# Modulation sums beside the feed-forwards: turned in 32x32 squares on VectorE and folded by four products a layer, in place of 128x128 turns on TensorE

## Chip, cores, metric

One core of one Trainium2 chip runs the whole program. The metric is device time in microseconds (us), the median over the runs; lower is better.

## What is computed

Six transformer layers on 256 tokens of 1024 channels (float32 throughout): four with a feed-forward, then two with 64 routed experts. Each layer is steered by modulation vectors of 6 x 1024 numbers: one condition vector times a 1024 x 6144 matrix.

```python
def first_block(x, c, ...):                      # 4 layers
    cond = jax.nn.silu(c)
    for i in range(DEPTH):
        mod = cond @ ada_w[i] + ada_b[i]
        sh_a, sc_a, g_a, sh_f, sc_f, g_f = jnp.split(mod, 6, axis=-1)
        h = modulate(rms_norm(x, norm_g[i, 0]), sh_a, sc_a)
...
        x = x + g_a[:, None, :] * rms_norm(y, norm_g[i, 1])
        h = modulate(rms_norm(x, norm_g[i, 2]), sh_f, sc_f)
        y = jnp.square(jax.nn.relu(h @ ffn_w1[i])) @ ffn_w2[i]
        x = x + g_f[:, None, :] * rms_norm(y, norm_g[i, 3])

def second_block(x, c, ctx, c_ctx, ...):         # 2 layers
    for l in range(DEPTH_2):
        mod = jax.nn.silu(c) @ w_mod[l] + b_mod[l]
        mod_c = jax.nn.silu(c_ctx) @ w_mod[l] + b_mod[l]
...
```

## The kernel before

Channels lie on the 128 partitions, tokens along the free dimension. All weights of the layers stream through `ring`, eight buffers of 1 MiB that SyncE refills in a fixed order as TensorE frees them.

**The two streams of a feed-forward.** `ffn` on TensorE has an up part (two turns of eight steps j; 32 matmul instructions a step at L1160, the very first step at L832 and L844 together with the norm) and a down part (two turns of two steps k; 128 instructions a step at L1179). In the up part ScalarE applies the relu out of PSUM (L1822, two buffers `f_r`, four PSUM banks) and VectorE squares it (L2353); the down part starts when all sixteen squares are there. After the down part comes the mean square of the result (`mean_square`, L858), its inverse root on ScalarE (L1666, L1667), and VectorE's closing pass (L2194, L2198), which also uses `gains`, made from the modulation vectors by `mods`.

**The modulation vectors, made beside it.** `mod_plan` cuts the 1024 x 6144 matrices into 72 jobs of 512 columns, 62 of which lie beside the feed-forwards. A job is two pieces of 1 MiB (half a job: 512 of the 1024 rows), loaded from `mod_stream` by GpSimd's queue (`mod_loads`, L2751) into the two halves of `mod_w`. VectorE multiplies each 128x512 chunk by one condition value per partition and adds up (`mod_piece`, L2028 for the first chunk, L2031 for the others, each waiting on the one before), so eight instructions ("steps") make a job with one condition vector (tables `mod`) and sixteen one with two (`mod2`, with two accumulators). `UP_WORK` and `down_pieces` say which pieces VectorE does in which step of the feed-forward; its order is fixed: in an up step the pieces, then the square, then what `mod_block` does for a finished job.

What is left is the sum over the 128 partitions of the accumulator, which must come out with columns on partitions. TensorE turns the accumulator in four 128x128 transposes (`mod_columns`, L789) into a PSUM bank, within its own order of products, waiting for VectorE's last step; VectorE sums along the free dimension (L2050) and adds the bias (L2058). Beside the feed-forwards these are 86 banks: 22, 20, 20 and 24 in layers 0 to 3, because a `mod2` job has two.

`mod_loads` asks for a job's first piece when four steps of the job before are left, and for its second four steps before the middle of the job itself:

```python
n = mod_steps(key, i, turn) + (half * m["steps"][i] // 2 - 4)
```

With eight-step jobs these are the points at which the half of `mod_w` becomes free. Behind the first half of a sixteen-step job, and for its own second piece, the request comes four steps later than that.

At the end of layer 3 `mods2` makes the scales and shifts of the last two layers in sixteen small VectorE instructions, most of them waiting on the one before.

Of the kernel before, what the change touches and what calls it, by code (L numbers as in the profile page):

```python
# [13 lines left out]
P = 128  # L14
D = 1024
DC = D // P
T = 256
# [33 lines left out]
NVEC = _at  # L51
TAB_W = 6 * P + 2 * T

# [36 lines left out]

def down_fill(l, k):

    return k * (1 + (3 if l < DEPTH - 1 else 2))


def up_done(l, j):
# [3 lines left out]
def up_blocks(l):  # L100
    return sum(len(up_done(l, j)) for j in range(8))


def up_fill(l, j):

    return j + (1 if l < DEPTH - 1 else 2) * sum(len(up_done(l, i)) for i in range(j))

# [9 lines left out]
def plan():  # L117
    order = {}
    for l in range(DEPTH):
# [25 lines left out]

        mod_banks = [6] if l < DEPTH - 1 else [6, 5]
        order["ffn_up", l] = Phase([b for j in range(8) for b in [j % 4] + mod_banks * len(up_done(l, j))], 8, 2)
        order["ffn_down", l] = Phase([0, 6, 2, 5, 1, 6, 2, 5] if l < DEPTH - 1 else [0, 6, 5, 1, 6, 5, 2, 4], 8, 2)
        order["norm", 4 * l + 3] = Phase([7], 0)
    for l in range(DEPTH_2):  # L150
        if l == 0:
# [32 lines left out]
def mod_plan():  # L184
# [30 lines left out]
    assert all(n == 12 for n in done.values())  # L215
    return out, piece


# [117 lines left out]
def build(nc, stream, mod_stream, vec_d, tab_d, x_d, ctx_d, pos_d, out_d, h2_d, ff_d):  # L336
    ctx = ExitStack()
    with ctx:
# [39 lines left out]
        ax_cos, ax_sin = tab[:, 3 * P:3 * P + T], tab[:, 3 * P + T:3 * P + 2 * T]  # L378
        tri, ones, count1 = (tab[:, i * P + 2 * T:(i + 1) * P + 2 * T] for i in range(3, 6))
        Y = YS[:, 0:DC * T].rearrange("p (c t) -> p c t", c=DC)  # L380
        SQ = YS[:, DC * T:2 * DC * T].rearrange("p (c t) -> p c t", c=DC)
# [32 lines left out]
        mod_step = sem("mod_step")  # L414
        mod_added = sem("mod_added")
        sq_dve = sem("sq_dve")
        sq_act = sem("sq_act")
# [113 lines left out]
        mod_out_at = (1024, 3072, 6144, 10752, 12800, 1024)  # L531
        mod_acc, mod_acc_mla = region(13312, 2, 2, TC), [stat[:, 0, :], stat[:, 3, :]]
        mod_sum = route_s[:, 0:8].rearrange("p (n t) -> p n t", n=2)

# [138 lines left out]
        def mod_adds(key, i, turn):  # L673

            m = MOD_PLAN[key]
            return turn * sum(m["adds"]) + (m["add"] + sum(m["adds"][:i]))

        def mod_conds(key, i):

            return [0] if MOD_PLAN[key]["jobs"][i][0] == "mod" else [1, 2]  # L680
# [75 lines left out]
        def _(pe):  # L756
# [26 lines left out]
            def mod_columns(ph, k, key, i, turn):  # L783

                pe.wait_ge(mod_step, mod_steps(key, i, turn) + MOD_PLAN[key]["steps"][i])
                for n in range(len(mod_conds(key, i))):
                    out, full = bank(ph, k + n, turn)
                    for q in range(4):
                        m = nc.tensor.transpose(out[:, q * P:(q + 1) * P], mod_acc_of(key, i, n)[:, q * P:(q + 1) * P], ident)  # L789
                    m.then_inc(full, 1)  # L790

            def first_mods():
# [352 lines left out]
            def ffn(l):  # L1145
                ph = PLAN["ffn_up", l]

                def body(turn):
                    first = isinstance(turn, int) and turn == 0
                    for j in range(8):  # L1150
                        if first and j == 0:
                            first_pair(2 * l + 1, ph)
                        else:
                            w, used = take(ph, j, turn)
                            out, full = bank(ph, up_fill(l, j), turn)
                            for i in range(2):
# [7 lines left out]
                            m.then_inc(full, 1)  # L1164
                        for i in up_done(l, j):
                            mod_columns(ph, up_fill(l, j) + 1, ("up", l), i, turn)
                turns(pe, ph, body, True)
                ph = PLAN["ffn_down", l]
                pe.wait_ge(hidden_ready, 16 * (l + 1))
                with pe.Fori(0, ph.turns) as turn:  # L1170
                    for k in range(2):
                        at = down_fill(l, k)
                        out, full = bank(ph, at, turn)
                        at += 1
                        for i in range(2):
# [7 lines left out]
                        m.then_inc(full, 1)  # L1183
                        for i in down_jobs(l, k):
                            mod_columns(ph, at, ("down", l), i, turn)
                            at += len(mod_conds(("down", l), i))

# [441 lines left out]
            for l in range(DEPTH):  # L1629
                (mla, stick, retention)[l % 3](l)  # L1630
                mean_square(4 * l + 1)
                keep_warm(6)
                ffn(l)
                mean_square(4 * l + 3)
                keep_warm(3)
            for l in range(DEPTH_2):
# [7 lines left out]
        def _(act):  # L1644
# [51 lines left out]
            def post_norm(s, ph):  # L1696
# [8 lines left out]
                if ph.turns == 1:  # L1705
                    for k in (1, 3):
                        one(k, slice(2 * k, 2 * k + 2), 0)
                else:
                    with act.Fori(0, ph.turns) as turn:
                        one(down_fill(s // 2, 1), bass.ds(turn * 4 + 2, 2), turn)  # L1710
                inverse_root(PLAN["norm", 2 * s + 1], 0, RSTD[:, 0:T], left)
# [101 lines left out]
            def ffn(l):  # L1813
                ph = PLAN["ffn_up", l]

                def body(turn):
                    for j in range(1 if isinstance(turn, int) and turn == 0 else 0, 8):
                        b = wait_filled(act, ph, up_fill(l, j), turn)
                        n = turn * 8 + (16 * l + j - 1)
# [164 lines left out]
        def _(dve):  # L1984
# [54 lines left out]
            def mod_block(ph, k, key, i, turn):  # L2039
# [12 lines left out]
                for n in range(len(mod_conds(key, i))):  # L2052
# [5 lines left out]
                    tt(out, mod_sum[:, n, :], bias, ADD).then_inc(mod_added, 1)  # L2058

            def first_mods():  # L2060
                ph = PLAN["mod", 0]
# [21 lines left out]

            def added(l):

                return (12 * (l + 1) + 8 * l if l < DEPTH else 12 * DEPTH + 24 * 2) - 4

            def mods(l, parts=(0, 1, 2, 3)):

                dve.wait_ge(mod_added, added(l) if l else {0: 0, 1: 6, 3: MOD_PLAN["down", 0]["add"]}[parts[0]])  # L2090
                if l == 0 and parts == (0,):
# [15 lines left out]
            def mods2(l):  # L2107
                dve.wait_ge(mod_added, added(DEPTH))
                for i in range(2):
# [40 lines left out]
            def post_norm(s, ph):  # L2150
# [20 lines left out]
                else:  # L2171
                    l = s // 2
                    with dve.Fori(0, ph.turns) as turn:
                        for k in range(2):
                            at = down_fill(l, k) + 1
                            for i, half in down_pieces(l, k):
# [3 lines left out]
                            for i in down_jobs(l, k):  # L2180
                                mod_block(ph, at, ("down", l), i, turn)
                                at += len(mod_conds(("down", l), i))
                if s == 1:
# [149 lines left out]
            def ffn(l):  # L2333
# [9 lines left out]
                def body(turn):  # L2343
# [3 lines left out]
                    for j in range(8):  # L2347
                        for i, half in UP_WORK[l][j]:
                            mod_piece(("up", l), i, half, turn)
                        if not first or j:  # L2350
                            wait_drained(dve, ph, up_fill(l, j), turn)
                            r = pairs(f_r[:, j % 2, :])
                            tt(f_h[:, bass.ds(turn * 16 + 2 * j, 2), :], r, r, MUL)\  # L2353
                                .then_inc(hidden_ready, 1)
                        for i in up_done(l, j):
                            mod_block(ph, up_fill(l, j) + 1, ("up", l), i, turn)
                turns(dve, ph, body, True)
# [369 lines left out]
        def _(pool):  # L2727
# [10 lines left out]
            def mod_loads(key):  # L2738

                m = MOD_PLAN[key]  # L2740

                def body(turn):
                    for i in range(len(m["jobs"])):
                        for half in range(2):

                            n = mod_steps(key, i, turn) + (half * m["steps"][i] // 2 - 4)
                            if not isinstance(n, int) or n > 0:
# [291 lines left out]
def shape_constants():  # L3039
# [4 lines left out]
    for m in range(P):  # L3044
# [6 lines left out]
    tab = np.concatenate([np.eye(P), np.full((P, P), 1.0 / D), rot, np.cos(ang), np.sin(ang), before, np.ones((P, P)),  # L3051
                          np.broadcast_to(1.0 + q, (P, P))], 1)
    p = np.arange(P)
# [153 lines left out]
```

## Time and profile before

| what | us |
|---|---|
| median of 3 runs | 3365.63 |
| lowest, highest | 3365.51, 3372.58 |
| span of the profiled execution | 3371.8 |
| time of the run nearest to that span, taken as its own | 3372.58 |
| TensorE busy in it | 3187.8 (95%) |
| VectorE busy in it | 1277.8 (38%) |

The profile is of one execution. Its span reaches from the first to the last instruction; 0.8 us lie around it if the slowest run is the profiled one. A busy TensorE counts overlapping instructions once. Lines are those of the kernel before; a float32 product is two matmul instructions. "[5.25 <-DMA ...]" in a row of a timeline is how long the engine had been idle and what ended it.

### The profile page before, as it was taken

The page shows a single profiled execution, that of the slowest core. Times are in us where ns is not written, and L with a number is a line of the kernel's source. Part 1 is how long each engine was busy: PE and PEld are TensorE (multiplying, and loading weights), DVE is VectorE, ACT ScalarE, POOL GpSimd, SP SyncE. Part 2 cuts the span into 40 slices and gives each one's busy share as a digit, 9 for nine tenths or more (in the row PEclk, how much of TensorE's full clock was granted, in tenths as well). Part 3 has the DMA queues.
Part 4 walks back from the last instruction along what each step waited for, and adds up shares of the span by engine and source line. Part 5 has one row for each costly group of instructions (what it writes and reads, how often), then busy time and mean ns, then how long its engine had stood idle before and what let it go on. Part 6 is the DMA issues. An engine that isn't in the chain of part 4 may idle for free.

```text
span 3371.8 us, 39704 instructions
## 1 busy us (share of the span) xinstructions
PE 3187.8 (95%) x14310; PEld 2152.6 (64%) x14310; DVE 1277.8 (38%) x3018; ACT 546.3 (16%) x1148; POOL 401.6 (12%) x462
## 2 busy tenths in 40 slices
PE   7999999999999999999999999998999998899897
PEld 5878878888888888888664434443445575333333
DVE  4766534565014565476442322222212033111112
ACT  3300122001021003200031211111112022111011
POOL 0000120001010000000220222221113001010000
PEclk9999999999999999999999999999999999999999
DMA  8687625774435773466300699999995216999996
GB/s 317 256 305 299 256 108 200 290 290 156 153 122 222 292 284 112 175 251 259 114 26 21 258 383 378 357 389 360 362 338 201 77 38 277 409 416 414 395 398 247
DMA packets 135329, 860.25 MB, mean 255 GB/s; under 512 B 20592, under 2 KB 24048, under 8 KB 37744
## 3 DMA queue, kind: packets, MB, share of 16 engines
q1 hardware_dynamic: 94000, 664.84, 50.2%
q0 software_dynamic: 40288, 191.41, 16.6%
q8 instruction: 109, 1.79, 0.2%
q10 hardware_dynamic: 864, 1.65, 0.1%
q14 instruction: 68, 0.56, 0.0%
HBM read 845.75 MB, written 35.13 MB: 261 GB/s over the span
## 4 chain that ended last, share of the span: by engine, by line
PE 76%; DMA 13%; DVE 6%; issue 2%; ACT 1%; SPq 1%; POOL 0%; POOLq 0%; DVEq 0%; ACTq 0%
PE ps L777 15%; PE ps L1179 12%; PE ps L1466 11%; DMA ring<-stream_in 10%; PE ps L1160 8%; PE ps L874 8%; PE ps L1490 6%; PE ps L1508 3%; DMA arena<-mod_stream_in 3%; DVE arena L2031 2%; PE ps L1427 1%; PE ps L789 1%; PE ps L832 1%; PE ps L841 1%; PE ps L1281 1%
## 5 line engine op out<-in xcount | busy, mean ns | idle before, releaser
L1466 PE MATMUL ps<-ring,arena 128*64 128x512 f32 (+2 forms) x2112 | 569.8, 641 | 78.0 <-DMA ring<-stream_in 76.3
L2031 DVE SCALAR_TENSOR_TENSOR arena<-arena,cond 128x512 f32<-128x512 f32 x602 | 426.7, 748 | 95.8 <-DMA arena<-mod_stream_in 86.7
L1466 PEld LDWEIGHTS ps<-ring,arena 128*64 128x64 f32 (+2 forms) x2112 | 202.9, 152 | 389.8 <-issue 385.7
L1179 PE MATMUL ps<-arena,ring 128*128 128x256 f32 x2048 | 445.1, 379 | 4.1 <-DVE arena L2353 4.1
L1179 PEld LDWEIGHTS ps<-arena,ring 128*128 128x128 f32 x2048 | 387.9, 190 | 57.1 <-issue 5.0
L1160 PE MATMUL ps<-H,ring 128*128 128x256 f32 x1920 | 420.8, 380 | 0.0
L1160 PEld LDWEIGHTS ps<-H,ring 128*128 128x128 f32 x1920 | 363.5, 190 | 48.5
L1490 PE MATMUL ps<-ring,arena 128*64 128x512 f32 (+2 forms) x1056 | 283.4, 602 | 17.2 <-issue 8.4
L1658 ACT ACTIVATE arena<-ps 128x512 f32<-128x512 f32 (+2 forms) x331 | 167.5, 506 | 720.5 <-PE ps L777 278.1
L2553 DVE TENSOR_TENSOR arena<-arena,ps 128x256 f32<-128x256 f32 x76 | 32.0, 421 | 589.4 <-ACT arena L1917 589.3
L1490 PEld LDWEIGHTS ps<-ring,arena 128*64 128x64 f32 (+2 forms) x1056 | 93.6, 144 | 178.9 <-issue 169.5
L1997 DVE COPY arena<-ps 128x512 f32<-128x512 f32 (+2 forms) x146 | 69.0, 477 | 343.4 <-PE ps L777 189.1
L874 PE MATMUL ps<-H,ring 128*128 128x256 f32 x896 | 196.7, 380 | 0.2
L2751 POOL DMA_DIRECT2D arena<-mod_stream_in x124 | 65.9, 532 | 1015.4 <-DVE arena L2031 822.1
L874 PEld LDWEIGHTS ps<-H,ring 128*128 128x128 f32 x896 | 169.4, 190 | 25.1 <-ACT H L1837 2.4
L777 PE MATMUL ps<-ring,H 128*128 128x256 f32 x768 | 167.8, 379 | 0.7 <-DVE H L2361 0.7
L777 PEld LDWEIGHTS ps<-ring,H 128*128 128x128 f32 x768 | 145.4, 190 | 22.7 <-issue 2.5
L777 PE MATMUL ps<-arena,ring 128*128 128x256 f32 (+1 forms) x496 | 136.8, 435 | 3.3 <-DVE arena L2233 1.9
L2897 POOL DMA_INDIRECT arena<-moe_in,slot_token x76 | 78.7, 1035 | 480.2 <-DVE slot_token L2540 425.7
L1917 ACT ACTIVATE arena<-ps 128x256 f32<-128x256 f32 x76 | 29.2, 384 | 606.5 <-PE ps L1466 606.5
L777 PEld LDWEIGHTS ps<-arena,ring 128*128 128x128 f32 x496 | 93.8, 190 | 44.3 <-issue 31.2
L777 PE MATMUL ps<-arena 128*128 128x128 f32 (+2 forms) x608 | 114.5, 330 | 2.5 <-ACT arena L1658 1.2
(290 smaller groups left out, 3156.7 us busy)
## 6 DMA issues: line engine op xcount, KB each, us to landing
ring<-stream_in SPq DMA_DIRECT2D x611, 1024.0 KB
arena<-mod_stream_in POOLq DMA_DIRECT2D x130, 1024.0 KB, 5.1
arena<-mod_stream_in SPq DMA_DIRECT2D x8, 1024.0 KB, 13.1
YS<-mod_stream_in SPq DMA_DIRECT2D x6, 1024.0 KB, 5.2
moe_out<-zeros POOLq DMA_DIRECT2D x18, 256.0 KB, 7.9
arena<-stream_in SPq DMA_DIRECT2D x4, 1024.0 KB, 5.9
stat<-stream_in SPq DMA_DIRECT2D x2, 1024.0 KB, 4.7
moe_in<-YS POOLq DMA_DIRECT2D x1, 2048.0 KB, 7.1
```

Of the source, the lines that this page charges most:

```text
L777: m = mm(out, lhs, rhs, start=(i == 0), stop=(i == len(pairs) - 1))
L874: m = mm(out[:, i * T:(i + 1) * T], w[:, off + c * width + i * P:off + c * width + i * P + P], r, start=(c == 0), stop=(c == len(rhs) - 1))
L1160: m = mm(out[:, i * T:(i + 1) * T], w[:, c * 256 + i * P:c * 256 + i * P + P], h_lat[c], start=(c == 0), stop=(c == DC - 1))
L1179: m = mm(out[:, i * T:(i + 1) * T], w[:, c * P:(c + 1) * P], f_h[:, 16 * half + c, :], start=(half == c == 0), stop=(half == 1 and c == 15))
L1466: m = mm(out[at, :], e_xt[:, k % 2, 4 * part + c, at], w[:, c * TC:(c + 1) * TC], start=(part == c == 0), stop=(part == 1 and c == 3))
L1490: m = mm(out[at, :], e_ht[:, c, at], w[:, c * D + half * 512:c * D + (half + 1) * 512], start=(c == 0), stop=(c == 1))
L1508: m = mm(ps[:, 2 * tb + half, :], t_spread[:, k % 2, tb * P:(tb + 1) * P], e_y[:, k % 2, half * 512:(half + 1) * 512], start=False, stop=( ...
L1658: return fn(out, in_(ps[:, b, :]), func, **kw).then_inc(drained[b], 1)
L1997: v.tensor_copy(out, src).then_inc(drained[b], 1)
L2031: ins = stt(acc, w, x, acc, MUL, ADD)
L2751: pool.dma_start(mod_w[:, half, :, :], src.rearrange("p (c n) -> p c n", c=4)).then_inc(mod_full[half], 16)
L2897: pool.indirect_dma_start(e_x[:, k % 2, :], None, h2[0:cols], bass.IndirectOffsetOnAxis(slot_token[:, at:at + 1], 0), bounds_check=cols - ...
```

## The change

TensorE's transposes in the feed-forwards, their PSUM banks and their waits are gone. For each finished accumulator VectorE transposes its 4 x 16 squares of 32x32 in place in one instruction (`mod_turn`), and sums each 32 (`mod_rows`, 16 numbers a partition). Each partition group of 32 then holds a partial sum, and after the layer's last mean square TensorE multiplies all rows of the layer with a stack of four 32x32 unit matrices (`mod_folded`: four products, one to each 32 partitions of one bank). VectorE adds the biases of the whole layer at once (`mod_finished`), between its loop and `mods`. The reload waits become the steps at which the half buffer was last read. The table grows by 32 columns.

```diff
-TAB_W = 6 * P + 2 * T
+QUAD = 32
+TAB_W = 6 * P + 2 * T + QUAD
...
-        mod_banks = [6] if l < DEPTH - 1 else [6, 5]
-        order["ffn_up", l] = Phase([b for j in range(8) for b in [j % 4] + mod_banks * len(up_done(l, j))], 8, 2)
-        order["ffn_down", l] = Phase([0, 6, 2, 5, 1, 6, 2, 5] if l < DEPTH - 1 else [0, 6, 5, 1, 6, 5, 2, 4], 8, 2)
+        order["ffn_up", l] = Phase([j % 4 for j in range(8)], 8, 2)
+        order["ffn_down", l] = Phase([0, 1], 8, 2)
         order["norm", 4 * l + 3] = Phase([7], 0)
+        order["mod_fold", l] = Phase([6], 0)
...
+            def mod_folded(l):                                   # TensorE
+                ph, (_, n) = PLAN["mod_fold", l], fold_groups(l)
+                b, _ = ph.fill(0)
+                _, full = bank(ph, 0)
+                pe.wait_ge(mod_added, mods_before(l + 1))
+                rows = mod_rows[:, 0:n, :].rearrange("p n (q a) -> p n q a", a=P // QUAD)
+                for a in range(P // QUAD):
+                    at = slice(a * QUAD, (a + 1) * QUAD)
+                    m = mm(ps[at, b, 0:4 * n].rearrange("p (n q) -> p n q", q=4), fold, rows[:, :, :, a], start=True, stop=True)
+                m.then_inc(full, 1)
...
-                        for i in up_done(l, j):
-                            mod_columns(ph, up_fill(l, j) + 1, ("up", l), i, turn)
...
-                        for i in down_jobs(l, k):
-                            mod_columns(ph, at, ("down", l), i, turn)
-                            at += len(mod_conds(("down", l), i))
...
                 mean_square(4 * l + 3)
+                mod_folded(l)
                 keep_warm(3)
...
+            def mod_reduced(key, i, turn):                       # VectorE, in place of mod_block
...
+                for n in range(len(mod_conds(key, i))):
...
+                    v.transpose(mod_turn, mod_acc_of(key, i, n)).then_inc(mod_turned, 1)
+                    dve.wait_ge(mod_turned, made)
+                    v.tensor_reduce(out, mod_turn.rearrange("p (j k) -> p j k", k=QUAD), AX.X, ADD).then_inc(mod_added, 1)
+
+            def mod_finished(l):
+                b = wait_filled(dve, PLAN["mod_fold", l], 0)
+                for ((table, to), n), (row, first_block, blocks) in fold_groups(l)[0].items():
...
+                    last = tt(out, ps[:, b, 4 * row:4 * (row + blocks)], bias, ADD)
+                last.then_inc(drained[b], 1)
+                wait_drained(dve, PLAN["mod_fold", l], 0)
...
                             for i in down_jobs(l, k):
-                                mod_block(ph, at, ("down", l), i, turn)
-                                at += len(mod_conds(("down", l), i))
+                                mod_reduced(("down", l), i, turn)
+                if s % 2:
+                    mod_finished(s // 2)
                 if s == 1:
                     mods(0, (3,))
...
-                m = MOD_PLAN[key]
+                m, keys = MOD_PLAN[key], list(MOD_PLAN)
+                last = min(m["steps"][-1], MOD_PLAN[keys[keys.index(key) - 1]]["steps"][-1])
...
-                            n = mod_steps(key, i, turn) + (half * m["steps"][i] // 2 - 4)
+                            n = mod_steps(key, i, turn) - (0 if half else (m["steps"][i - 1] if i else last) // 2)
```

`fold_groups(l)` lists which rows of `mod_rows` belong to which table: four groups in layer 0, three in layers 1 and 2, two in layer 3.

## Rows read from the trace of the kernel before

**Rows 1.** First line of the page.

```profile
span 3371.8 us, 39704 instructions
```

**Rows 2.** Windows, layers 0-3: us; PE, PEld, DVE, ACT, POOL; clock; DMA share; GB/s.

```profile
152.10:270.50 118.40, 110.57 (x522) 95.89 (x520) 77.79 (x125) 11.55 (x20) 10.60 (x20) 0.99 0.81 303
270.50:386.30 115.80, 115.80 (x560) 102.38 (x561) 74.69 (x121) 2.27 (x5) 7.42 (x14) 1.00 0.75 280
556.50:667.10 110.60, 107.69 (x513) 94.06 (x511) 64.50 (x105) 11.44 (x20) 8.48 (x16) 1.00 0.78 291
667.10:783.00 115.90, 115.87 (x561) 102.46 (x562) 74.89 (x121) 2.38 (x5) 7.42 (x14) 1.00 0.75 275
1054.90:1165.60 110.70, 107.78 (x514) 94.13 (x513) 64.61 (x105) 11.56 (x20) 8.48 (x16) 1.00 0.77 291
1165.60:1282.30 116.70, 116.06 (x561) 102.41 (x562) 74.66 (x121) 2.32 (x5) 7.43 (x14) 1.00 0.74 273
1399.10:1510.60 111.50, 109.47 (x530) 95.92 (x528) 81.40 (x143) 11.57 (x20) 6.37 (x12) 1.00 0.69 251
1510.60:1626.40 115.80, 115.80 (x560) 102.38 (x561) 72.21 (x122) 2.34 (x5) 5.83 (x11) 1.00 0.66 248
```

**Rows 3.** Timeline of TensorE, up part of layer 0 (start, us, what).

```profile
152.11 13.98 PE L1160 MATMUL ps<-H,ring 128*128 128x256 f32 x64
165.93 0.60 PE L789 MATMUL ps<-tab,arena 128*128 128x128 f32 x4
...
185.24 1.11 PE L789 MATMUL ps<-tab,arena 128*128 128x128 f32 x4 [3.40 <-DVE arena L2031]
...
270.47 4.79 PE L1179 MATMUL ps<-arena,ring 128*128 128x256 f32 x21 [1.25 <-DVE arena L2353]
```

**Rows 4.** Timeline of TensorE, layer 1, from up to down.

```profile
665.29 0.60 PE L789 MATMUL ps<-tab,arena 128*128 128x128 f32 x4
667.13 27.89 PE L1179 MATMUL ps<-arena,ring 128*128 128x256 f32 x128 [1.24 <-DVE arena L2353]
694.85 1.47 PE L789 MATMUL ps<-tab,arena 128*128 128x128 f32 x12
696.16 27.79 PE L1179 MATMUL ps<-arena,ring 128*128 128x256 f32 x128
```

**Rows 5.** Groups of instructions by line, VectorE, whole span.

```profile
L2031 DVE SCALAR_TENSOR_TENSOR arena<-arena,cond 128x512 f32<-128x512 f32 x602 | 426.7, 748 | 95.8 <-DMA arena<-mod_stream_in 86.7
...
L2050 DVE TENSOR_REDUCE route_s<-ps 128x4 f32<-128x512 f32 x92 | 61.1, 686 | 15.4 <-PE ps L789 13.7
...
L2028 DVE TENSOR_SCALAR arena<-arena,cond 128x512 f32<-128x512 f32 x86 | 39.5, 483 | 68.9 <-DMA arena<-mod_stream_in 66.6 <-issue 2.2
```

**Rows 6.** Line L2751, GpSimd's loads of modulation pieces, all 124.

```profile
DMA to landing us min/median/max: 5.0/5.1/9.3
```

**Rows 7.** Timeline of VectorE, up part of layer 3.

```profile
1421.10 0.88 DVE L2028 TENSOR_SCALAR arena<-arena,cond 128x512 f32<-128x512 f32 x2 [4.39 <-DMA arena<-mod_stream_in]
```

**Rows 8.** Timeline of VectorE, last step of the down part of layer 0.

```profile
369.19 0.88 DVE L2028 TENSOR_SCALAR arena<-arena,cond 128x512 f32<-128x512 f32 x2 [2.63 <-DMA arena<-mod_stream_in]
...
379.30 5.39 DVE L2031 SCALAR_TENSOR_TENSOR arena<-arena,cond 128x512 f32<-128x512 f32 x8 [5.25 <-DMA arena<-mod_stream_in]
```

**Rows 9.** Chain that ended last, end of layer 0 (start, us, what).

```profile
357.55 27.63 PE ps L1179 x128
...
386.49 3.47 PE ps L858 x16
...
391.01 0.88 DVE YS L2194 x2
```

**Rows 10.** Timeline of TensorE at the start: one-column products.

```profile
27.64 1.17 PE L802 MATMUL ps<-tab,stat 128*128 128x1 f32 x8
```

**Rows 11.** Chain that ended last, end of layer 3.

```profile
1628.66 0.26 DVE scale L2110 x2
...
1633.68 0.88 DVE YS L2194 x2
```

## Prediction before the run

> **What bounds the kernel now.** I read the page first, then the chain of work that ended last, then windows over the eight feed-forward parts, then the timelines of TensorE and VectorE inside them, then the groups by line. The execution's span is 3371.8 us [rows 1]. The windows are the main view: in the up and down parts of layers 0 to 3 TensorE is busy 97 to 100% at full granted clock except layer 0's up part (93%, clock 0.99), VectorE 58 to 73%, the DMA engines 66 to 81% [rows 2]. So TensorE sets the pace, and each thing in its order that is not a feed-forward product lengthens the stage.
>
> How much that is, the timelines tell. Two steps of an up part (64 instructions) go from 152.11 to 165.93, 13.82 us, so a step is 6.91 us, and the 15 steps that a window holds are 103.7 us [rows 3]. A down step of 128 instructions is 27.63 us [rows 9], four are 110.5 us. The windows are longer than that:
>
> - up: 118.4, 110.6, 110.7, 111.5 us, that is 14.7, 6.9, 7.0 and 7.8 us over;
> - down: 115.8, 115.9, 116.7, 115.8 us, that is 5.3, 5.4, 6.2 and 5.3 us over.
>
> In between stand the transposes: three banks of them hold the products up from 694.85 to 696.16, 1.31 us, or 0.44 us a bank [rows 4]; 86 banks are 37.6 us. The rest is waiting for VectorE to finish an accumulator, as the 3.40 us at 185.24 [rows 3], and the passage from up to down.
>
> **The change part by part.**
>
> *Transposes and waits off TensorE, up parts.* What stays of the excess is the passage: the last product of layer 1's up part ends where the transposes start, at 665.29, and the down part starts at 667.13 [rows 4]; relu and square lie between, 1.84 us. So at most 12.9, 5.1, 5.2 and 6.0 us go, 29.2 us in all, if VectorE's squares come no later than TensorE's steps. They may lag some steps behind, as four PSUM banks and two relu buffers stand between the engines; only the last one counts. In layers 1 and 2 nearly every step has one piece, about 3 us of VectorE work in a 6.91 us step, and it keeps up. In layer 3 a piece is eight instructions; at the pitch of the row 5.39/8 = 0.67 us [rows 8] a turn has 6 x 5.4 us of them, eight squares of about 0.65 and six sums of about 1.35 (below), 46 us against 55.3. It keeps up as well. In layer 0 five single jobs a turn reload each half of the buffer in turn: a piece cannot recur on a half within 2.9 (products) + 5.1 (landing, median [rows 6]) + 0.3 = 8.3 us, and two pieces in one step (j = 3, 4, 6) then run behind. Following the second turn so, with landings of 5.1 to 6.5, I have the last square 2.6 us late (0 if landings stay at the median and the lag is made up, 6 if they stay long). Layer 0 thus gives 10.3 (6.9 to 12.9), the four up parts **26.6 us**.
>
> *Down parts.* The four steps follow one another without transposes: 5.3 + 5.4 + 6.2 + 5.3 = **22.2 us**. The second turn's first bank must have been drained by VectorE; per step VectorE has 16.3 us of products, three pairs of transpose and sum (4.1) and an eviction, with at most 5 us of load waits, under 27.63.
>
> *VectorE's new pair.* The old pair is a sum out of PSUM of 0.69 us and a small add [rows 5]. The transpose of a 128x512 accumulator has no row. Its bounds are the nearest 128x512 instructions that read and write SBUF: 0.48 us (one tensor and a scalar, L2028) and 0.75 us (two tensors, L2031) [rows 5]. I take 0.65 for it and the same 0.65 to 0.69 for the sum, 1.35 us with the wait between. That adds about 0.5 us x 86 = 43 us to VectorE, hidden by its idle 27 to 42% of these windows.
>
> The Trainium skill, VectorE: DVE Perf Modes, section The three transpose paths, gives 311 ns for a 128x128 bf16 transpose in 32x32 squares; four of them would be an estimated 1.24 us per accumulator, and by that figure the sums of layers 0 to 2 would come about 1 us after the point at which the fold could start, taking some 3 us off the gain. No row here shows the instruction.
>
> *Reload waits.* They matter only where a sixteen-step job is involved. In layer 3's up part VectorE waited up to 4.39 us for a piece [rows 7], in layer 0's last down step 2.63 and 5.25 us [rows 8]. The requests now come four steps, 2.7 us, earlier, and the second also no longer waits on the job's own start; the next need lies 5.4 us or more later, so most of those waits go. They are worth nothing by themselves where TensorE is the bound; I count them as the cover that makes the terms above hold. The direction can't be a loss from this alone: the 248 to 303 GB/s of the windows grow by some 5% with the shorter stages, and the DMA engines are busy 0.81 of the time at the most [rows 2].
>
> *The fold at a layer's end, the price.* Today the chain runs mean square (3.47 us from 386.49), inverse root, and VectorE's closing pass at 391.01, 1.05 us after the mean square's end [rows 9]; `mods` is done by then. Afterwards the fold's eight instructions follow the mean square. Bounds: eight one-column products with a full stack of weights took 1.17 us at the start [rows 10]; at the spacing of the transposes (12 in 1.31 us [rows 4]) they are 0.9, partly under the mean square's own drain. Say 0.6 to 1.0 us after the mean square's end the bank is full; two to four adds, the wait for them and `mods` are 0.9 to 1.2 us of small instructions. The closing pass starts 1.5 to 2.3 us after the mean square instead of 1.05: I take +1.0 in layer 0 (one gain vector more) and +0.8 in layers 1 and 2. In layer 3 `mods2` already runs past the inverse root: from 1628.66 to 1633.68, 5.02 us [rows 11], while the mean square started at 1626.4 [rows 2], so the pass starts 3.8 us after its end. Afterwards it is 0.8 + 0.4 + 5.0 = 6.2, so +2.5. Together **-5.1 us**.
>
> *Does VectorE deliver the last sums in time?* The fold waits for them. Layer 0, counted from the end of the second turn's first step (357.55 - 1.31 = 356.2 [rows 9]): the last job began at +13.0 (369.19) and ended at +28.5 (379.30 + 5.39), with 5.25 of wait inside [rows 8]. After the change it begins some 1.4 later (longer pairs ahead), loses the 5.25, ends at about +24.7, and its step's three pairs are done at +28.8. The mean square ends at 27.63 + 3.47 = +31.1. So 2.3 us of slack.
>
> *The rest.* The table's 32 more columns and the changed PSUM order cost nothing that I can place: the table lands during the first loads. At most 0.3 us.
>
> **Sum.** 26.6 + 22.2 - 5.1 = 43.7 us. 3371.8 - 43.7 = 3328.1 us of span. The profiled execution stands 7 us above the median (3372.58 against 3365.63), and the parts in question don't depend on that; against the median it is 3365.6 - 43.7 = **3322 us**, 1.3% less. What follows (the two expert layers) starts its loads from routing results and moves with it.
>
> **The rivals.**
>
> 1. *Part of the gain is lost to late sums or late pieces.* Loads took up to 9.3 us [rows 6]. If landings in the feed-forwards go from 5.1 to about 8, layer 0's up part saves 7 or less, and the slack of 2.3 us at three layer ends turns into a wait of 3 to 5 us each. That gives 43.7 - 3 - 3 x 4 = 28 us or so: 3337, between 3330 and 3348. For it: the streams now run closer together. Against: ring refills are eight pieces ahead and the engines reached only 0.81.
> 2. *More than I count.* Layer 0 keeps pace (12.9) and the fold hides in the inverse root: +2.6 + 2.5, about 49 to 51 us, 3315 to 3317.
> 3. *Slower: a slow transpose.* The last sums of layers 0 to 2 end at +20.7 plus six pairs; at 1.35 us a pair it is +28.8, at 1.73 the slack is gone, and each further microsecond costs 6 us in each of four layers, 24 us in all. The gain is gone at 1.73 + 43.7/24 = 3.6 us a pair, a transpose of 2.9 us, four times the dearest row of its size; at 4.1 us it would be 3378. Beside it, the same page's section Rules for kernel authors advises TensorE for a 128x128 transpose; this change needs only 32x32 ones, and their price on this chip is what decides.
> 4. *The change does nothing.* It would have to be that TensorE is not the bound; the windows speak against it, and layer 1's down step has no other gap than the transposes [rows 4].
>
> **How the numbers follow.** The main case has 0.66, rival 1 0.20, rival 2 0.07, rival 3 0.04, rival 4 0.03. The main case's own range is 3314 to 3330: 10.3 may be 6.9 or 12.9, the layer ends 3.5 to 8, and the median itself moves with which of the 7 us apart executions falls in the middle. The range for 8 in 10 takes in most of rival 1 and the upper rival's start: 3311 to 3342. A change of 0.2% (6.7 us) is about what a measurement of this kernel can tell. Faster by more: 0.93; within it: 0.03; slower: 0.04.
>
> **What would show it.** In the profile after: up windows of 105.5 us (108 in layer 0), down windows of 110.5; no idle of TensorE on VectorE's accumulation; a transpose of 0.5 to 0.75 us; load waits ahead of L2031 and L2028 (together 153 us before [rows 5]) well down; the closing pass 1.8 to 2.1 us after the mean square, 6 in layer 3. Wrong would be: TensorE idle ahead of the fold on VectorE, up windows unchanged, or a pair over 1.8 us.

## The result, and the profile after

The changed kernel runs in 3337.0 us (median of four) against 3365.6 us: a ratio of 0.9901, 95% interval 0.9883 to 0.9918. One of the four executions took 11797 us; it is left out of the ratio, but the median of four lies between 3330.6 and 3343.4 because of it. Timed once more (e10 below), the kernel took 3333.2 us against 3368.5: 0.9897 (0.9881 to 0.9914). So it is 1.0% faster, where 1.3% (3322 us) was forecast; the range of 3311 to 3342 holds it.

The profiled execution of the changed kernel took 3330.5 us, 43.0 us of span less than the profiled one before [rows 1]:

```profile
span 3328.8 us, 39012 instructions
```

Of these 43.0 us, 38.3 lie in the first block, where the change is: the first 512-column product of the second block starts at 1609.26 instead of 1647.53. The rest, expert layers for the most part, took 1719.6 instead of 1724.3 us in these two executions; over the profiles of this study (e1 aside) it varies from 1719.6 to 1725.6, with no visible relation to the edits. So the experiments below are read at "the mark", the start of that product. The texts of what was expected count from a group of 256-column products 7.3 us ahead of it, "the start of the second block": 1640.2 before, 1601.9 after. The profiled run before happened to be a long one (3372.6 beside a median of 3365.6) and that after the shortest of its four, so the medians moved less than the two spans.

The up and down parts of layers 0 to 3 after the change (windows; columns as in [rows 2]):

```profile
152.00:264.20 112.20, 103.69 (x482) 91.00 (x480) 81.87 (x125) 11.65 (x20) 10.34 (x20) 0.98 0.83 318
264.20:378.00 113.80, 113.80 (x513) 99.66 (x514) 81.58 (x124) 1.08 (x2) 7.60 (x15) 0.97 0.76 286
548.60:654.00 105.40, 103.69 (x482) 90.99 (x480) 68.30 (x105) 11.45 (x20) 8.45 (x16) 1.00 0.80 301
654.00:764.70 110.70, 110.70 (x513) 97.51 (x514) 81.82 (x124) 1.28 (x3) 7.39 (x14) 1.00 0.79 293
1036.90:1142.20 105.30, 103.61 (x481) 90.89 (x479) 68.18 (x104) 11.36 (x20) 8.44 (x16) 1.00 0.81 301
1142.20:1253.00 110.80, 110.79 (x513) 97.61 (x514) 81.72 (x124) 1.33 (x3) 7.40 (x14) 1.00 0.79 292
1370.00:1475.30 105.30, 103.64 (x481) 90.94 (x479) 87.52 (x143) 11.35 (x20) 6.33 (x12) 1.00 0.74 270
1475.30:1586.10 110.80, 110.79 (x513) 97.62 (x514) 82.25 (x128) 1.35 (x3) 5.42 (x10) 1.00 0.67 247
```

Against [rows 2] layers 1 to 3 are what the products need: 105.4 us in the up part (103.7 of products, and the passage) and 110.6 in the down part, TensorE without another gap. VectorE is busier (68 to 88 us instead of 64 to 81 in the up parts) and it costs nothing there. Layer 0 stands out twice: its up part is 7 us longer than the others', and its down part 3 us, at a mean granted clock of 0.97. The timeline of TensorE at that passage:

```profile
264.17 113.80 PE L1201 MATMUL ps<-arena,ring 128*128 128x256 f32 x512 [8.51 <-DVE arena L2398]
```

It sat idle for 8.51 us, waiting for VectorE's last square (L2398, the L2353 of [rows 3], where the same row shows 1.25). And these are windows over the moments around it:

```profile
250.00:255.60 5.60, 5.60 (x27) 4.64 (x25) 4.27 (x7) 0.00 (x0) 0.53 (x1) 1.00 0.85 355
255.70:264.10 8.40, 0.00 (x0) 0.00 (x0) 7.08 (x11) 1.88 (x2) 0.74 (x2) 0.76 0.64 250
264.10:268.00 3.90, 3.83 (x9) 3.08 (x10) 3.69 (x6) 0.00 (x0) 0.31 (x1) 0.50 0.65 248
268.00:271.00 3.00, 3.00 (x10) 2.35 (x10) 2.00 (x3) 0.00 (x0) 0.53 (x1) 0.61 1.04 401
271.00:274.00 3.00, 3.00 (x16) 2.64 (x15) 1.01 (x2) 0.00 (x0) 0.53 (x1) 1.00 0.98 347
```

The granted clock (the column ahead of the DMA share) fell in the idle time and was 0.50, 1.2 instead of 2.4 GHz, until about 270. Nine matmul instructions in 3.9 us there, sixteen in 3.0 us after it. The passages of 1.7 us in layers 1 to 3 left it at 1.00.

VectorE's groups, to be read beside [rows 5]:

```profile
L2051 DVE SCALAR_TENSOR_TENSOR arena<-arena,cond 128x512 f32<-128x512 f32 x602 | 425.8, 748 | 41.1 <-DMA arena<-mod_stream_in 32.0
L2092 DVE STREAM_TRANSPOSE arena<-arena 128x512 f32<-128x512 f32 x86 | 60.9, 708 | 1.7
L2094 DVE TENSOR_REDUCE arena<-arena 128x512 f32 (+1 forms) x86 | 59.0, 686 | 9.5 <-DVE arena L2092 8.2
L2048 DVE TENSOR_SCALAR arena<-arena,cond 128x512 f32<-128x512 f32 x86 | 39.4, 482 | 42.4 <-DMA arena<-mod_stream_in 42.3
```

The transpose takes 0.71 us, the sum 0.69 out of SBUF as before out of PSUM. Waits for pieces fell from 153 to 74 us. The landings in layer 0's up part, before and after:

```profile
DMA to landing us min/median/max: 5.0/5.2/7.6
```

```profile
DMA to landing us min/median/max: 4.9/6.8/10.4
```

And the chain at the end of layer 0, to set beside [rows 9]: the mean square (L884), the fold (L815, eight instructions in 0.47 us), four adds, the gains, the closing pass.

```profile
377.97 3.45 PE ps L884 x16
381.42 0.47 PE ps L815 x8
381.89 0.02 issue
381.92 0.46 DVE mod L2105 x4
...
383.03 0.88 DVE YS L2239 x2
```

The closing pass starts 1.6 us after the mean square's end, where it was 1.05.

### The profile page after: what moved, and what is told of

It is laid out like the page before. It is cut to its first block, busy times and chain, and to the rows that moved or that the text cites. A ratio compares the mean times of both kernels' runs of the same rounds, so it can differ in the third digit from the quotient of the medians.

```text
span 3328.8 us, 39012 instructions
## 1 busy us (share of the span) xinstructions
PE 3141.5 (94%) x13998; PEld 2117.7 (64%) x13998; DVE 1326.4 (40%) x3030; ACT 546.2 (16%) x1148; POOL 401.0 (12%) x462
## 4 chain that ended last, share of the span: by engine, by line
PE 79%; DMA 13%; DVE 4%; issue 1%; ACT 1%; SPq 1%; POOL 0%; POOLq 0%; ACTq 0%; DVEq 0%
PE ps L791 15%; PE ps L1201 13%; PE ps L1485 11%; DMA ring<-stream_in 10%; PE ps L1186 10%; PE ps L900 8%; PE ps L1509 7%; PE ps L1527 3%; DMA arena<-mod_stream_in 2%; PE ps L1446 2%; PE ps L858 1%; DVE arena L2051 1%; PE ps L867 1%; PE ps L1300 1%; PE ps L870 1%
## 5 line engine op out<-in xcount | busy, mean ns | idle before, releaser
L1485 PE MATMUL ps<-ring,arena 128*64 128x512 f32 (+2 forms) x2112 | 559.3, 627 | 78.5 <-DMA ring<-stream_in 76.9
L1201 PEld LDWEIGHTS ps<-arena,ring 128*128 128x128 f32 x2048 | 391.0, 191 | 68.7 <-issue 15.2
L1509 PE MATMUL ps<-ring,arena 128*64 128x512 f32 (+2 forms) x1056 | 284.4, 603 | 21.4 <-DMA ring<-stream_in 11.3
## 6 DMA issues: line engine op xcount, KB each, us to landing
arena<-mod_stream_in SPq DMA_DIRECT2D x8, 1024.0 KB, 13.3
```

The lines of the kernel that those rows point to most:

```text
L1201: m = mm(out[:, i * T:(i + 1) * T], w[:, c * P:(c + 1) * P], f_h[:, 16 * half + c, :], start=(half == c == 0), stop=(half == 1 and c == 15))
L1485: m = mm(out[at, :], e_xt[:, k % 2, 4 * part + c, at], w[:, c * TC:(c + 1) * TC], start=(part == c == 0), stop=(part == 1 and c == 3))
L1509: m = mm(out[at, :], e_ht[:, c, at], w[:, c * D + half * 512:c * D + (half + 1) * 512], start=(c == 0), stop=(c == 1))
```

## Experiments

Two questions: what made layer 0 fall short, and which of the change's two halves brings the gain. Theory A: in layer 0 the loop of the two half buffers (use, request, landing, use) is too slow for twenty pieces, so the last square is late. Rival B: VectorE's longer pair of transpose and sum makes it late. Theory C: the down part of layer 0 then loses time to the clock. Each of e1 to e9 is a single execution; layer 0's parts scatter by up to 2 us between executions, those of layers 1 to 3 by less than 0.1 where the code is the same.

**e1. Half the bytes a load, layer 0's up part.**

```diff
-pool.dma_start(mod_w[:, half, :, :], src.rearrange("p (c n) -> p c n", c=4))
+cut = 2 if key == ("up", 0) else 4
+pool.dma_start(mod_w[:, half, 0:cut, :], src.rearrange("p (c n) -> p c n", c=4)[:, 0:cut, :])
```

> The changed kernel, with each load of layer 0's up part cut to half its bytes (512 KiB; the other two chunks are whatever lies in the buffer, so layer 0's and 1's modulation is not the reference's). Disputed: why the up part of layer 0 still takes 112.1 us when layers 1 to 3 take 105.3. Theory A (late pieces: a half buffer is asked for when it is free and lands a median of 6.8 us later, and that loop sets VectorE's pace): landings fall to 3 to 4 us, the last square comes on time, the up part falls to 105 to 106 us, TensorE's 8.5 us of idle time ahead of the down part to about 1.3, and the down part from 113.8 to 110.8 us. Rival B (VectorE's longer pair of transpose and sum is what is late): no byte count changes that work, so the up part stays above 110 us.

Measured: up part 108.3 us, down part 112.1. The landings and TensorE's wait (line and timeline):

```profile
DMA to landing us min/median/max: 3.8/5.1/7.4
```

```profile
261.56 10.80 PE L1201 MATMUL ps<-arena,ring 128*128 128x256 f32 x42 [4.51 <-DVE arena L2398]
```

Neither number came: half the bytes land only a quarter sooner, 5.1 instead of the 3 to 4 us that A had named, so the test was weaker than meant. The direction is A's: less landing, less lateness, with VectorE's work unchanged. (Behind the mark this kernel takes 92 us longer than the changed one; its values are not the reference's, and why it takes longer is open.)

**e2. Transposes of layer 0's up part left out, the sum taken of the accumulator as it is.**

```diff
-v.transpose(mod_turn, mod_acc_of(key, i, n)).then_inc(mod_turned, 1)
+if key != ("up", 0):
+    v.transpose(mod_turn, mod_acc_of(key, i, n)).then_inc(mod_turned, 1)
...
```

> The changed kernel with the transposes of layer 0's up part left out (VectorE sums the accumulator unturned, so layer 0's and 1's modulation is not the reference's); each of 10 accumulators costs VectorE 0.7 us less. Theory A (late pieces set the pace): what is saved is waited for at the next piece, since its request comes with the last use of its half and not with the sum; the up part of layer 0 stays at 110 us or more. Rival B (VectorE's work sets the pace): five accumulators of the second turn give 3.5 us, the up part falls to 108 to 109 us.

Measured: 109.9 us. Between both numbers, and alone it tells nothing: four kernels with the changed kernel's layer 0 took 112.3, 112.2, 112.1 and 110.5 us there (the one above, e3, e10, e7), so one run can't tell 109.9 from 110.5.

**e3. TensorE kept busy between layer 0's up and down part.**

```diff
+if l == 0:
+    keep_warm(6, 20)
 pe.wait_ge(hidden_ready, 16 * (l + 1))
```

> The changed kernel with 20 dummy products (40 instructions, about 8.6 us) on TensorE between layer 0's up and down part, where it now sits idle for 8.5 us. Theory C (the granted clock falls in that idle time to its lower level, and the first 7 us of the down part run at half speed): the clock in the first 10 us of the down part stays at 1.00, and the down part of layer 0 takes 110.8 us like the others instead of 113.8, while its start stays within 1 us of where it was (the dummies may push it 0 to 1.5 us). Rival (the 3 us are waits for weights or for a bank): the down part stays at 113 to 114 us.

Measured: up part 112.2, down part 110.5 us, the mark at 1606.07, 3.2 us earlier. The windows from the last product of the up part, and from the first of the down part:

```profile
255.60:264.20 8.60, 8.60 (x42) 7.57 (x41) 8.20 (x13) 1.88 (x2) 1.06 (x2) 1.00 0.50 180
264.20:271.00 6.80, 6.80 (x33) 5.99 (x32) 4.29 (x6) 0.00 (x0) 0.96 (x2) 1.00 0.96 370
```

The clock held at 1.00 and the 3 us are gone, with the squares as late as before. C is shown.

**e4. The change with the reload waits of before.**

```diff
-n = mod_steps(key, i, turn) - (0 if half else (m["steps"][i - 1] if i else last) // 2)
+n = mod_steps(key, i, turn) + (half * m["steps"][i] // 2 - 4)
```

> The changed kernel with the reload waits of before. Prediction's step: the earlier requests are cover and worth nothing by themselves. If so, layers 1 and 2 keep their 105.3 and 110.8 us; in layer 3's up part VectorE gets up to 4.4 us of waits per piece back and may lag, up part 105.3 to 110; the sums at the ends of layers 0 to 2 come 5 us later than now, while the fold has only 1.3 to 1.5 us to spare, so each of these three ends grows by 3 to 4 us. Start of the second block at 1612 to 1620 instead of 1601.9. If the reload waits do nothing at all: 1602 to 1603.

Measured: the mark at 1645.76, 1.8 us ahead of the kernel before (3.5 if one allows for layer 0's up part, which began at 153.85 instead of 152.11 without the edit's doing). The up parts are 114.0, 105.4, 105.5, 107.5 us; but the closing passes start 10.3, 8.3, 14.5 and 15.1 us after the first mean square product instead of 5.2, 4.9, 4.9 and 9.5. The fold at the end of layer 2, and the window behind it:

```profile
1281.90 0.50 PE L815 MATMUL ps<-arena,tab 128*32 128x80 f32 x8 [9.48 <-DVE arena L2094]
```

```profile
1282.00:1288.00 6.00, 6.00 (x26) 4.79 (x26) 5.47 (x20) 3.67 (x11) 0.00 (x0) 0.66 0.01 3
```

TensorE waits 9.48 us for VectorE's last sum, and its clock is 0.66 behind the wait. Expected were waits of 3 to 4 us. Lateness adds up over the down steps: in the last two of layer 2 VectorE waited 19.3 us for pieces, 6.6 in the changed kernel. The clock adds to it. With the old reload waits nearly the whole gain is lost.

**e5. The reload waits alone, on the kernel before.** The inverse of e4's diff.

> The kernel before with the new reload waits alone (the transposes stay on TensorE). Theory of the main part (the gain is the transposes and waits in TensorE's order): only waits for late accumulators can go, so the up part of layer 3 falls from 111.5 to about 110.4 us and the down part of layer 2 from 116.7 to 115.8; second block starts at 1637 to 1640 instead of 1640.2. Rival (the earlier reloads bring most of the gain): at or below 1620.

Measured: the mark at 1645.83, 1.7 us earlier; up parts 116.9, 110.6, 110.6, 109.8, down parts 115.9 each, as the theory of the main part expected (109.8 instead of 110.4 in layer 3). The feed-forwards with their ends became 4.2 us shorter; in layer 1's attention 2.9 us were lost to the clock, where the kernel before had 1.00 throughout:

```profile
505.50:512.30 6.80, 6.12 (x18) 3.91 (x19) 2.15 (x5) 1.57 (x4) 2.66 (x4) 0.50 0.00 0
```

No stage of the edit lies there, and what set it off is open. So alone each half is worth some 2 to 4 us, together 38.3.

**e6. Layer 0's pieces spread evenly.**

```diff
-UP_WORK = [[[], [(0, 0)], [(0, 1)], [(1, 0), (1, 1)], [(2, 0), (2, 1)], [(3, 0)], [(3, 1), (4, 0)], [(4, 1)]]]
+UP_WORK = [[[(0, 0)], [(0, 1)], [(1, 0)], [(1, 1)], [(2, 0)], [(2, 1), (3, 0)], [(3, 1)], [(4, 0), (4, 1)]]]
...
+late = l == 0 and j == 7          # pieces of step 7 behind its square
```

> The changed kernel with layer 0's ten pieces a turn spread evenly over the up steps (one a step from step 0 on, two in steps 5 and 7) and those of step 7 behind the square, so that the last square waits for no piece. Theory A (with C): the up part of layer 0 falls from 112.1 to 105.3 to 106 us, the clock holds, the down part takes 110.8; the second block starts 9 to 10.5 us earlier, at about 1592. Rival B (VectorE has too much to do in layer 0): the squares still come late, up part above 108 us.

Measured: up part 112.5, down part 113.4 us, the mark at 1609.77. Nothing gained, and landings a median of 8.4 us:

```profile
DMA to landing us min/median/max: 5.0/8.4/10.8
```

A's form "two pieces in one step run behind" is not borne out: this order, with two such steps instead of three, is no better. What can still be late is the number: with two half buffers a pair of pieces takes a use (2.9), a request and a landing, 10 us at 6.8 us of landing, and ten pairs are an estimated 100 us, without the squares and sums between. B's number came too, so e9 had to decide.

**e7. Layer 3's fold ahead of its mean square.**

```diff
+if l == DEPTH - 1:
+    mod_folded(l)
 mean_square(4 * l + 3)
-mod_folded(l)
+if l < DEPTH - 1:
+    mod_folded(l)
```

> The changed kernel with the fold of layer 3 ahead of its mean square instead of behind it. VectorE's last sums there end 0.1 us after TensorE's last product, so the fold need not wait, and the 16 small instructions that make the last scales and shifts (5.0 us) run beside the mean square. Expected if the fold's place is what made layer 3's end 2.1 us longer: closing pass about 5.9 us after the last down product instead of 9.3, second block at 1598 to 1599 instead of 1601.9. If the fold's place costs nothing: 1601.9.

Measured: the closing pass starts 5.5 instead of 9.5 us after the first mean square product; the down part is 0.66 us longer, as the fold now stands in it. From that first product to the mark it is 19.96 instead of 23.34 us, so 2.7 us are gained. (The mark itself is at 1603.11; the other 3.4 us are layer 0's scatter and the start.)

**e8. Every transpose twice.**

```diff
+v.transpose(mod_turn, mod_acc_of(key, i, n)).then_inc(mod_turned, 1)
+dve.wait_ge(mod_turned, made * 2 - 1)
 v.transpose(mod_turn, mod_acc_of(key, i, n)).then_inc(mod_turned, 1)
-dve.wait_ge(mod_turned, made)
+dve.wait_ge(mod_turned, made * 2)
```

> The changed kernel with every transpose done twice (VectorE's pair 2.2 instead of 1.5 us; the output is the reference's). Prediction's steps: VectorE's work is covered in the up parts of layers 1 to 3 (105.3 us stays, to within 0.5), and the ends of the layers have a slack of 1.3 to 1.5 us (layers 0 to 2) and 3.3 us (layer 3); six pairs lie in the chain to the last sum, 4.4 us more, so the closing passes of layers 0 to 2 come 2.9 to 3.1 us later each and that of layer 3 0 to 1 us. Layer 0's up part: A says 0 to 2 us longer, B says 3.5 us or more. Rival: if VectorE were the bound anywhere in layers 1 to 3, their up parts would grow by 3 us or more.

Measured: up parts 111.2, 105.5, 105.4, 105.4 us, so layers 1 to 3 did cover it, and layer 0 did not grow, against B: there VectorE waited 13.3 us in all for pieces, where the changed kernel waited 21.0 and, in e10, 15.2. The closing passes came 4.5, 4.2, 4.7 and 1.2 us later (expected 3 and 0 to 1), and the mark at 1629.82, 20.6 us later: more than the 14.6 of the four ends; the stretches behind these are 1.4 to 2.2 us longer each. The end of layer 0, TensorE's timeline and windows:

```profile
384.08 0.52 PE L815 MATMUL ps<-arena,tab 128*32 128x88 f32 x8 [4.43 <-DVE arena L2096]
```

```profile
376.00:384.00 8.00, 3.65 (x17) 2.86 (x16) 7.25 (x11) 1.98 (x4) 0.00 (x0) 0.95 0.00 0
384.00:390.00 6.00, 5.92 (x21) 4.57 (x22) 5.23 (x21) 3.19 (x10) 3.44 (x7) 0.50 0.36 132
390.00:396.00 6.00, 6.00 (x30) 5.26 (x29) 2.39 (x7) 2.32 (x7) 5.07 (x10) 1.00 0.97 302
```

After 4.43 us of idle time the clock is 0.50 for the next 6 us. So a late sum cost its lateness here and then a stretch at half speed.

**e9. Two more half buffers for layer 0.** Jobs 1 and 3 of a turn load into `YS`, free in the up part, and are counted on other semaphores; each piece is asked for one job ahead.

```diff
+if key == ("up", 0) and i % 2:
+    return mod_mla[:, half, :, :], ff_loaded[half], (turn * 2 + (i // 2 + 2)) * 16
...
+if key == ("up", 0) and i:
+    n = mod_steps(key, 0, turn) + 4 if i == 1 else mod_steps(key, i - 2, turn) + 4 * (half + 1)
```

> The changed kernel with two more half buffers in layer 0's up part: jobs 1 and 3 of each turn load into YS, which is free there, so each piece is asked for a whole job ahead. Bytes, VectorE's instructions and their order are the changed kernel's. Theory A, sharpened after the spread order changed nothing (a half buffer recurs only after its use, the request and a landing of 6.8 us, about 10 us for two pieces, so 20 pieces can't pass in 105 us whatever their order): up part of layer 0 at 105.4 to 106 us, no idle time of TensorE over 2 us, clock 1.00, down part 110.6; second block starts about 10 us earlier than 1601.9, near 1592. Rival (DMA bandwidth is the limit in layer 0, 318 GB/s and 0.83 busy): the loads only land later, up part stays at 110 us or more.

Measured: up part 105.5, down part 110.6 us, the mark at 1600.07, 9.2 us earlier than the changed kernel's. Windows of both parts, landings, and TensorE at the passage:

```profile
152.00:257.50 105.50, 104.37 (x484) 91.72 (x482) 81.78 (x125) 11.55 (x22) 10.56 (x20) 1.00 0.85 340
257.50:368.20 110.70, 110.14 (x510) 97.19 (x511) 81.79 (x124) 1.89 (x3) 7.39 (x14) 1.00 0.78 293
```

```profile
DMA to landing us min/median/max: 4.9/9.9/14.9
```

```profile
258.06 12.13 PE L1205 MATMUL ps<-arena,ring 128*128 128x256 f32 x55 [1.70 <-DVE arena L2402]
```

A landing now takes 9.9 us in the median, longer than ever, and VectorE's busy time is that of the changed kernel (81.8 us), but nobody waits for a piece, because the request goes out a job earlier. VectorE's longest waits in the up part (us in total, times, longest), first of the changed kernel, then of this one:

```profile
DVE arena L2051 <- DMA arena<-mod_stream_in: 17.4, 7, 4.6
DVE arena L2398 <- ACT arena L1842: 6.5, 4, 3.2
DVE arena L2048 <- DMA arena<-mod_stream_in: 3.6, 4, 1.3
```

```profile
DVE arena L2402 <- ACT arena L1846: 20.5, 9, 4.9
```

The 21.0 us for pieces are gone; VectorE waits for ScalarE's relu instead. That decides for A against B (same work) and against the bandwidth rival (340 GB/s where 318 went before).

**e10. The changed kernel again.**

> The changed kernel once more, in five rounds against the one before. Question: the first block became 38.3 us shorter in the profile (1640.2 to 1601.9), but the medians lay 28.6 us apart. If the expert layers vary from run to run and on both kernels alike (rest of the span 1724 to 1738 us so far), the ratio comes out near (3366 - 38)/3366 = 0.9886. If the change also costs something behind 1602 us, it stays near 0.9915 to 0.992.

Measured: 3333.2 us against 3368.5, ratio 0.9897 (0.9881 to 0.9914); layer 0's parts 112.1 and 112.1 us, the mark at 1608.48. The interval holds 0.9886, what the first block's 38.3 us alone would give. Whether some 3 us are lost in the expert layers is not settled by this, but the profiles show no loss behind the mark: 1722.2 us here, 1724.3 in the kernel before.

Two things differ from the first profile of the same kernel. The landings in layer 0's up part were shorter, with the last square as late (TensorE idle for 8.30 us); and the clock came back sooner, so the down part lost 1.5 us to it and not 3:

```profile
DMA to landing us min/median/max: 5.0/5.9/8.9
```

```profile
263.62 11.64 PE L1201 MATMUL ps<-arena,ring 128*128 128x256 f32 x46 [8.30 <-DVE arena L2398]
```

```profile
263.70:266.50 2.80, 2.80 (x7) 2.26 (x8) 2.69 (x5) 0.00 (x0) 0.17 (x1) 0.50 0.57 205
266.70:270.00 3.30, 3.30 (x17) 2.91 (x16) 2.11 (x3) 0.00 (x0) 0.53 (x1) 1.00 0.85 333
```

**e11. Extra half buffers and layer 3's fold together**, the diffs of e9 and e7.

> The changed kernel with the two extra half buffers in layer 0 and the fold of layer 3 ahead of its mean square. Sum of both single expectations: first block 10 + 3 us shorter than the changed kernel's, second block at 1589 us; ratio to the kernel before near (3366 - 38 - 13)/3366 = 0.985, 0.003 to 0.004 under the changed kernel's of the same call.

Measured: 3320.7 us against 3368.5, ratio 0.9863 (0.9846 to 0.9879), the mark at 1597.12: 50.4 us ahead of the kernel before, 12.1 ahead of the changed one. This version beats both; its advantage over the changed kernel of e10 is 0.0034, the intervals do not overlap (up to 0.9879 against 0.9881 and more), nor do the runs (3319.4 to 3322.1 us against 3330.0 to 3334.1), and the stages show it directly (105.5, 110.6 us in layer 0, closing pass of layer 3 at 5.5 us).

## Why the prediction came out as it did, step by step

The sum was 43.7 us; the first block gave 38.3. By the terms, from the same points of both traces:

| term | predicted | measured |
|---|---|---|
| up parts, layers 1, 2, 3 | 5.1, 5.2, 6.0 | 5.2, 5.2, 6.0 |
| up part, layer 0 | 10.3 (6.9 to 12.9) | 6.1 |
| down parts, layers 1, 2, 3 | 5.4, 6.2, 5.3 | 5.2, 6.1, 5.2 |
| down part, layer 0 | 5.3 | 2.2 |
| layer ends 0 to 3 | -1.0, -0.8, -0.8, -2.5 | -0.5, -0.2, -0.2, -2.2 |

**The number** owes something to chance. The 3337.0 us lie in the stated range, but outside the main case's own, 3314 to 3330. That is also rival 1's figure, though the waits at the layer ends that made up most of its price did not come. Layer 0 gave 7.3 us less than its two terms, and the ends, put 2.0 us too dear, hid a part of that. What lies between the first block's 38.3 us and the 28.6 (in e10 35.3) between the medians is not explained by any term.

**TensorE as the bound** was right. In six of eight parts the gain is what the rows of before gave, to 0.2 us, and a step is 6.91 us there.

**Layer 0's up part is the step that failed in size.** The prediction had the mechanism, the half buffer that can't recur faster than use plus landing. With landings of 5.1 to 6.5 us, from the median of all loads before [rows 6], it had the last square 2.6 us late, 6 at the most; it came 6.8 us late. Landings took 6.8 us in the median and up to 10.4. But the median is not the whole of it: in e10 it was 5.9, inside what was assumed, and the square was as late. Whether the long landings or the fixed order of pieces, squares and sums makes up the rest is open; e9 shows that asking earlier removes it. The prediction also blamed steps with two pieces, which e6 does not bear out. That the landing row of before was short because TensorE's pauses held both streams back is likely, but was not tested; e9's 9.9 us show how far landings stretch when requests overlap more.

**Layer 0's down part failed outright**: the prediction did not have the clock. It counted an idle TensorE by its idle time alone. e3 shows that the 8.5 us also cost 3.1 us behind them, and in e10 8.30 us cost 1.5. The rows of before held a sign of it: behind the 3.40 us at 185.24 four transposes took 1.11 us, those at 165.93 only 0.60 [rows 3], and the clock of the kernel before was 0.50 there:

```profile
185.00:188.20 3.20, 2.96 (x9) 2.57 (x10) 2.46 (x6) 0.00 (x0) 0.53 (x1) 0.50 0.57 184
```

**The pair on VectorE** was put at 1.35 us, transpose 0.65 between 0.48 and 0.75; the transpose is 0.71. In the down parts' loops a pair takes 1.6 us, 0.17 of it waiting between the two. The slack ahead of the fold was put at 2.3 us and is 1.3 to 1.5 in layers 0 to 2: enough, and e8 and e4 show what its loss costs. The Trainium skill, VectorE: DVE Perf Modes, section The three transpose paths, led to an estimate of 1.24 us for this instruction by its bf16 figure for 128x128; here 512 columns of float32 take 0.71 us, and the measurement decides.

**The fold's price** was too high by half: its eight instructions take 0.47 us where two rows of before had led to 0.9 to 1.2; why they are faster than those was not tested. Layer 3, where `mods2` comes behind the fold, cost 2.2 of the 2.5 expected.

**The reload waits as cover** was the right reading and too modest in number. The prediction put them at nothing alone; at the mark they bring 1.7 us (e5), and without them the rest brings 1.8 (e4). The prediction never said what the change would be worth without its cover: 36 us less.

**The rivals.** Rival 1, late pieces, is what happened in layer 0, though not at the layer ends, where it had put most of its price. The slow transpose (rival 3) did not come; e8 doubled the instruction and lost 20.6 us of 38.3, where its rule (24 us a microsecond, above a slack of 1.73 us a pair) would give some 14 for a pair of 2.3. The four ends alone cost 14.6; most of the rest lies in the stretches behind them, which in layer 0 began at half clock.

## What to carry to other kernels

Take a buffer's reload loop (use, request, landing) as a rate and multiply it out over the stage before taking a wait off the engine that paces it: landings measured while that engine pauses may be too short, and here asking one job earlier was worth 9 us where another order of the pieces was worth nothing. Two edits that are each worth a few us can be worth 38 together when one is the cover of the other, so price an edit with and without its cover. And a longer idle stretch of TensorE can cost twice, once for itself and once for what follows at half clock: here 8.3 to 8.5 us cost another 1.5 to 3.1.

## What the runs showed of the hardware

- After 8.51 us without a product TensorE's granted clock was 0.50 for some 6 us (the changed kernel, layer 0), and after 4.43 us likewise (e8, layer 0's end); after 8.30 us in a second execution of the changed kernel it was 0.50 for only 3 us (e10). With dummy products in the gap it stayed at 1.00 (e3).
- A load of half the bytes landed in a median of 5.1 us (e1) where the full one took 6.8 in one execution and 5.9 in another (e10), and with requests a job ahead a full one took 9.9 us, at 340 GB/s (e9).
- VectorE's 32x32 transpose of a 128x512 float32 tile takes 0.71 us, a sum of 512 columns 0.69 us from SBUF as from PSUM.
